# Low halves moved from the Vector engine to GpSimd in two stages, and other places for the pieces of the attention tail

## The chip, the core and the metric

The program runs on one NeuronCore of a Trainium2 chip. Its engines work side by side, each through its own list of instructions in order: TensorE (PE in the rows, with PEld for its weight loads), VectorE (DVE), ScalarE (ACT), GpSimd (POOL) and the queue that issues most transfers (SP). They wait for each other through semaphores. The metric is device time of one execution, in microseconds (us); lower is better. The kernel before takes 3465.18 us, the median of three runs that lie between 3463.68 and 3468.54.

## The reference, cut to what matters

Two layers of an encoder for 512 tokens of width 1024, all in float32:

```
for l in range(2):
    h = hybrid_mixer(x, ...)            # 8 differential heads (two softmax maps each) and 8
                                        # 2-D neighbourhood heads, concatenated, times w_out
    x = layer_norm(alpha * x + h)
    f = peer_ffn(x, ...)                # product-key retrieval, below
    x = layer_norm(alpha * x + f)

peer_ffn:  q  = x @ wq                              # 8 heads, two halves of 128
           s1, s2 = scores against 2 x 128 keys     # top 16 of each, then top 16 of the sums
           g  = softmax(top scores);  idx = e1 * 128 + e2
           h  = gelu(x . u_tab[idx]);  out = sum of (g * h) * v_tab[idx]
```

Three quarters of the tokens (384) are not gathered: the kernel multiplies them by all 16384 rows of `u_tab`, weighs the result by a dense matrix of gates (zero where an expert was not picked) and multiplies that by `v_tab`. The last 128 tokens gather their rows.

## The kernel before, in words

Exactness comes from splitting: each float32 operand is stored as a high half (a copy to the type fp32r, made by ACT) and a low half (operand minus high half, one subtraction over 128x2048 values), and each product is three matmuls (`three_pass`): high by high, high by low, low by high. So every block of weights needs an ACT copy and a subtraction before PE may start on it. All streams have two buffers: `raw`, `hi` and `lo` of block n are those of block n-2.

A layer has five stages with a barrier between them: `project`, `attend`, `route`, `gates`, `experts`. The change touches three.

*attend* walks over 64 units (4 tiles of 128 queries by 16 heads, differential and neighbourhood heads mixed). For unit u PE runs the scores of unit u+3, the product with the values of unit u-2 and the transposes of unit u; DVE adds the bias and takes the row maximum (line 731, one instruction for each map) and for a differential head mixes the two maps (lines 741 to 746); ACT takes the exponentials. When the 16 heads of a query tile are done, its tail follows: reading and scaling the heads, transposing them, multiplying by the two halves of `w_out`, adding, layer norm. The tail is cut in pieces, and tables (`PE_SLOTS`, `DVE_SLOTS`, ...) say after which unit, counted from the tile's first, each engine runs each piece. A slot of 16 or more lies among the next tile's units. The second half of `w_out` is loaded into the buffer of the first when `mul_1` has freed it, and is needed by `mul_2`.

*route* has 24 blocks: 8 of `wq` (one for each head, with the key scores) and 16 of u with the product for 384 tokens. DVE does the top-16 selection, one head after the other (`topk`), in about three blocks each. Between its steps (`after`) it makes the low halves of the coming blocks. POOL subtracts indices for a lookup (line 1140, two instructions for each head), which DVE reduces (line 1043).

*gates* builds the gate matrix of the 384 tokens from one-hot matrices and goes on with u blocks: 12 groups, each with 8 steps. In a step DVE writes the one-hot matrices of 4 tokens (four instructions of line 1255, one of line 1258), PE multiplies them (line 1286) and then runs 6 matmuls of the u block. The one-hot buffers are two deep, so DVE may start step u+2 when PE has finished the product of step u. At step 4 DVE also makes the low half of the next block (line 1247). POOL issues four gathers at the stage's start and is idle after them.

Of the kernel before, what the change touches and what calls it, by code (L numbers as in the profile page):

```python
# [516 lines left out]
def attend(nc, l, a, per, diff, qkv, tb, lam, sem, rpb_scratch, parts_scratch):  # L517
# [9 lines left out]
    with ExitStack() as ctx:  # L527
# [31 lines left out]
        turned, moved, summed = sem("a_turned"), sem("a_moved"), sem("a_summed")  # L559
        pow_asked, pow_done = sem("a_pow_asked"), sem("a_pow_done")  # L560
# [87 lines left out]
        def _(pool):  # L648
# [12 lines left out]
            def tail(qt, piece):  # L661
                if piece == "read_diff":
                    pool.wait_ge(pow_asked, 2 * qt + 1)
                    nc.gpsimd.tensor_tensor(ms[:, 1, :], ms[:, 0, :], per["mhalf"][:, 0:NDH],
                                            ALU.pow).then_inc(pow_done, 1)
                if piece == "stats":
                    pool.wait_ge(pow_asked, 2 * qt + 2)
                    nc.gpsimd.tensor_tensor(rs[:, 1:2], rs[:, 0:1], per["mhalf"][:, 0:1],
                                            ALU.pow).then_inc(pow_done, 1)
# [45 lines left out]
        def _(dve):  # L715
# [39 lines left out]
            def tail(qt, piece):  # L755
# [38 lines left out]
                if piece == "norm":  # L794
                    norm_apply(nc, dve, chain, xt, mv, lnp[:, 0, :], lnp[:, 1, :], rs[:, 1:2], pow_done, 2 * qt + 2)
# [95 lines left out]
def route(nc, l, a, per, xh, xl, picks, stream, tail, hidden_scratch, sem):  # L891
# [8 lines left out]
    SPLITS = [("half", "best")] * 2 + [("half", "best", "keys")] * 6  # L900
# [5 lines left out]
    with ExitStack() as ctx:  # L906
# [108 lines left out]
        def _(dve):  # L1015
# [30 lines left out]
            def topk(j):  # L1046

                due = iter(range(3 + sum(len(q) for q in SPLITS[:j]), BLOCKS + 1))

                def after(step):  # L1050
                    if step in SPLITS[j]:
                        split(next(due))

# [11 lines left out]
                after("half")  # L1065
# [7 lines left out]
                after("best")  # L1073
# [16 lines left out]
                after("keys")  # L1090
# [7 lines left out]
            for n in range(1, 3):  # L1098
                split(n)
# [32 lines left out]
        def _(pool):  # L1132

            for j in range(PH):
                idxf = vf[j % 2][:, :, :].rearrange("p (b f) k -> p b f k", f=2)
                for f in range(2):
                    pool.wait_ge(placed, j + 1)
                    if j >= 1:
# [4 lines left out]
                                            ALU.subtract).then_inc(offset, 1)  # L1143

# [39 lines left out]
def gates(nc, l, a, per, xh, xl, picks, stream, tail, stored, hid_out, gate_scratch, hidden_scratch, sem):  # L1184
# [9 lines left out]
    with ExitStack() as ctx:  # L1194
# [49 lines left out]
        def _(dve):  # L1244
            def split_u(i, k):
                dve.wait_ge(u_split, i * TPI + (GB + k + 1))
                nc.vector.tensor_tensor(u_lo[k % 2][:, :, :], u_raw[k % 2][:, :, :], u_hi[k % 2][:, :, :].bitcast(F32),  # L1247
                                        ALU.subtract).then_inc(u_ready, 1)

# [502 lines left out]
```

## Time and profile before

| | us |
|---|---|
| median of three runs | 3465.18 |
| the profiled execution | 3473.33 |
| its span | 3471.5 |
| PE busy in the span | 3242.8 (93%) |
| DVE busy | 2541.5 (73%) |
| ACT busy | 1238.2 (36%) |
| POOL busy | 882.0 (25%) |

The stages of the second layer in this span: `attend` from 1905 to 2150, `route` from 2150 to 2412, `gates` from 2412 to 2618, `experts` from 2618 to the end. The first layer has the same pattern. Busy is time in which an engine ran an instruction; overlapping instructions count once. A row of the trace gives the start, the duration, the engine, the line, what is written and what is read, and in square brackets the engine's idle time before it and who ended it.

### The profile page before, as it was taken

Reading aid. Unit: us, or ns where it says so; the run is one execution under the profiler, and the core shown is the slowest. Engines: PE = TensorE matmul, PEld = TensorE weight load, DVE = VectorE, ACT = ScalarE, POOL = GpSimd, SP = SyncE. Lnnn points to the kernel's source line nnn. Section 1 sums busy time; section 2 is a strip of 40 time slices with the busy share of each in tenths; the row PEclk is TensorE's granted clock in tenths of the full one; section 3 lists DMA queues with packets and bytes.
Section 4 is the critical chain, followed back from the end, with each engine's and each line's share of the span. In section 5 each row is a group of like instructions: output and inputs, shape, how many; then the busy total and the mean of one; then the engine's idle time right before and its main releaser. Section 6 shows DMA issues by size and latency. Waiting matters only on the chain. (4 is left out here: it accounts for less than half of the span.)

```text
span 3471.5 us, 49403 instructions
## 1 busy us (share of the span) xinstructions
PE 3242.8 (93%) x17110; PEld 2854.6 (82%) x17110; DVE 2541.5 (73%) x5172; ACT 1238.2 (36%) x1716; POOL 882.0 (25%) x624
## 2 busy tenths in 40 slices
PE   6989799899999999999879887998999999999997
PEld 5966589899899999988658665898998999999886
DVE  2166478999688878878721764789996888787787
ACT  2255333344333333333322642333443333333332
POOL 0030001100255545433200200011002555454332
PEclk8989899999999999999989898999999999999999
DMA  7541224445899999989675412244468999998896
GB/s 246 160 113 64 88 85 135 169 181 226 302 356 338 349 328 340 319 308 350 222 229 154 135 39 99 74 146 158 181 236 318 341 362 347 311 343 311 316 350 226
DMA packets 361706, 811.60 MB, mean 234 GB/s; under 512 B 51246, under 2 KB 222766, under 8 KB 327246
## 3 DMA queue, kind: packets, MB, share of 16 engines
q1 hardware_dynamic: 287822, 541.22, 45.5%
q0 software_dynamic: 73728, 268.47, 20.7%
q8 instruction: 78, 1.28, 0.2%
q14 instruction: 78, 0.64, 0.1%
HBM read 718.38 MB, written 99.09 MB: 235 GB/s over the span
## 5 line engine op out<-in xcount | busy, mean ns | idle before, releaser
L221 PE MATMUL o_bank<-v_hi,w_hi 128*128 128x512 f32 x1536 | 599.6, 390 | 10.2 <-DVE w_lo L1526 10.2
L222 PE MATMUL o_bank<-v_lo,w_hi 128*128 128x512 f32 x1536 | 600.6, 391 | 0.0
L223 PE MATMUL o_bank<-v_hi,w_lo 128*128 128x512 f32 x1536 | 600.4, 391 | 0.0
L158 POOL DMA_INDIRECT g_ring<-in_peer_u,g_idx x256 | 363.8, 1421 | 794.0 <-DVE g_ring L168 743.6
L158 POOL DMA_INDIRECT g_ring<-in_peer_v,g_idx x256 | 369.8, 1445 | 508.4 <-DVE x_sb L176 453.9
L221 PE MATMUL h_bank<-x_hi,ws_hi 128*128 128x384 f32 x1152 | 387.1, 336 | 4.5 <-PEq L1194 4.5
L223 PE MATMUL h_bank<-x_hi,ws_lo 128*128 128x384 f32 x1152 | 387.0, 336 | 0.0
L222 PE MATMUL h_bank<-x_lo,ws_hi 128*128 128x384 f32 x1152 | 386.7, 336 | 0.0
L1511 DVE TENSOR_TENSOR v_lo<-v_raw,v_hi 128x2048 fp32r<-128x2048 f32 x128 | 292.9, 2288 | 124.9 <-ACT v_hi L1446 123.0
L168 DVE SCALAR_TENSOR_TENSOR g_ring<-g_ring,x_sb 128x1024 f32<-128x1024 f32 x256 | 306.4, 1222 | 97.8 <-DMA g_ring<-in_peer_u,g_idx 97.3
L176 DVE SCALAR_TENSOR_TENSOR x_sb<-g_ring,g_h,x_sb 128x1024 f32<-128x1024 f32 x256 | 328.4, 1283 | 56.1 <-DMA g_ring<-in_peer_v,g_idx 37.7
L1446 ACT CAST v_hi<-v_raw 128x2048 fp32r<-128x2048 f32 x128 | 244.9, 1913 | 346.7 <-PE o_bank L223 315.1
L221 PEld LDWEIGHTS o_bank<-v_hi,w_hi 128*128 128x128 f32 x1536 | 289.6, 189 | 69.6 <-issue 10.8
L223 PEld LDWEIGHTS o_bank<-v_hi,w_lo 128*128 128x128 f32 x1536 | 289.5, 188 | 60.3
L222 PEld LDWEIGHTS o_bank<-v_lo,w_hi 128*128 128x128 f32 x1536 | 289.5, 188 | 58.9
L221 PE MATMUL r_bank<-x_hi,ws_hi 128*128 128x384 f32 (+1 forms) x768 | 278.1, 362 | 21.6 <-DVE x_lo L252 11.7
L223 PE MATMUL r_bank<-x_hi,ws_lo 128*128 128x384 f32 (+1 forms) x768 | 272.9, 355 | 0.0
L222 PE MATMUL r_bank<-x_lo,ws_hi 128*128 128x384 f32 (+1 forms) x768 | 272.8, 355 | 0.0
L1255 DVE TENSOR_SCALAR onehot<-iota,key1T,gateT 128x128 f32<-128x128 f32 x768 | 213.9, 342 | 34.1 <-PE g_bank L1286 26.4
L1286 PE MATMUL g_bank<-onehot 128*128 128x128 f32 x1536 | 208.4, 279 | 26.9 <-DVE onehot L1258 26.9
L1286 PEld LDWEIGHTS g_bank<-onehot 128*128 128x128 f32 x1536 | 199.2, 194 | 36.6 <-DVE onehot L1258 33.4
L221 PEld LDWEIGHTS h_bank<-x_hi,ws_hi 128*128 128x128 f32 x1152 | 217.2, 189 | 7.7 <-issue 5.1
(187 smaller groups left out, 6014.8 us busy)
## 6 DMA issues: line engine op xcount, KB each, us to landing
ws_raw<-in_uT SPq DMA_DIRECT2D x128, 1024.0 KB
v_raw<-in_peer_v SPq DMA_DIRECT2D x128, 1024.0 KB
gates_T<-gate_stage SPq DMA_DIRECT2D x12, 4096.0 KB, 12.6
g_raw<-gates_T SPq DMA_DIRECT2D x128, 384.0 KB
w_raw<-in_w_in SPq DMA_DIRECT2D x24, 1024.0 KB, 7.4
ws_raw<-hidden_T SPq DMA_DIRECT2D x56, 384.0 KB
w_out_half<-in_w_out SPq DMA_DIRECT2D x8, 2048.0 KB, 7.9
ws_raw<-in_peer_wq SPq DMA_DIRECT2D x16, 1024.0 KB
```

The source lines that it names most:

```text
L158: nc.gpsimd.indirect_dma_start(out=tail.ring[n % RING][:, :], out_offset=None, in_=table.rearrange("l e d -> (l e) d"), in_offset=bass.Ind ...
L168: nc.vector.scalar_tensor_tensor(row, row, 1.0, xt, ALU.mult, ALU.mult, accum_out=tail.h[:, bass.ds(base + j, 1)]).then_inc(tail.used, 1)
L176: nc.vector.scalar_tensor_tensor(xt, tail.ring[j % RING][:, :], tail.h[:, bass.ds(base + j, 1)], xt, ALU.mult, ALU.add).then_inc(tail.used, 1)
L221: nc.tensor.matmul(out, lh, rh, start=start, stop=False)
L222: nc.tensor.matmul(out, lh, rl, start=False, stop=False)
L223: return nc.tensor.matmul(out, ll, rh, start=False, stop=stop)
L1255: nc.vector.tensor_scalar(A[u % 2][:, t, :], iota[:, :], key1[:, bass.ds(col, 1)], gate[:, bass.ds(col, 1)], ALU.is_equal, ALU.mult)
L1286: ins = nc.tensor.matmul(bank[u % 4][:, t * NK:(t + 1) * NK], A[u % 2][:, t, :], B[u % 2][:, t, :], start=True, stop=True)
L1446: nc.scalar.copy(v_hi[k][:, :, :], v_raw[k][:, :, :]).then_inc(v_split, 1)
L1511: nc.vector.tensor_tensor(v_lo[k][:, :, :], v_raw[k][:, :, :], v_hi[k][:, :, :].bitcast(F32), ALU.subtract).then_inc(v_ready, 1)
```

## The change

In *route* and *gates* the subtraction that makes the low half is issued by POOL and not by DVE. POOL's program in *route* takes two or three subtractions ahead of each head's pair for the lookup, in a fixed order; the first three blocks (`FIRST_SPLITS`) stay with DVE. In *gates* POOL makes all twelve, behind its four gathers. In *attend* the tables get other numbers, the power that POOL takes for the heads gets a semaphore pair of its own, and the piece `read_diff`, which overwrites the buffer that `mul_3` of the tile before reads, waits for it.

```
-        PE_SLOTS = {"turn_na": 20, "turn_diff": 22, "mul_0": 24, "mul_1": 25, "mul_2": 29, "mul_3": 30}
+        PE_SLOTS = {"turn_na": 20, "turn_diff": 23, "mul_0": 26, "mul_1": 27, "mul_2": 30, "mul_3": 31}
-        DVE_SLOTS = {"read_diff": 18, "read_na": 20, "gain": 20, "add_0": 28, "add_1": 33, "stats": 33, "norm": 34}
+        DVE_SLOTS = {"read_diff": 18, "read_na": 20, "gain": 21, "add_0": 30, "add_1": 35, "stats": 37, "norm": 39}
-        SP_SLOTS = {"mul_1": 25}
+        SP_SLOTS = {"mul_1": 27}
...
                 if piece == "read_diff":
                     dve.wait_ge(o_read[0], qt + 1)
+                    if qt >= 1:
+                        dve.wait_ge(hid, 2 * qt)
...
-    SPLITS = [("half", "best")] * 2 + [("half", "best", "keys")] * 6
+    FIRST_SPLITS = 3
+    SPLITS = [2, 2, 3, 3, 3, 3, 3, 3]
...
-                after("half")
...
-                after("best")
...
-                after("keys")
...
+            def split(n):
+                pool.wait_ge(hi_done, n + 1)
+                pool.wait_ge(lo_done, n)
+                nc.gpsimd.tensor_tensor(wl[n % 2][:, :, :], raw[n % 2][:, :, :],
+                                        wh[n % 2][:, :, :].bitcast(F32), ALU.subtract).then_inc(lo_done, 1)
+
+            n = FIRST_SPLITS
             for j in range(PH):
+                for _ in range(SPLITS[j]):
+                    split(n)
+                    n += 1
...
-                        if u == GU // 2:
-                            split_u(i, k + 1)
...
+            for g in range(1, NGH + 1):
+                pool.wait_ge(u_split, GB + g + 1)
+                nc.gpsimd.tensor_tensor(u_lo[g % 2][:, :, :], u_raw[g % 2][:, :, :], u_hi[g % 2][:, :, :].bitcast(F32),
+                                        ALU.subtract).then_inc(u_ready, 1)
```

POOL in *route* and *gates*, first before and then after. `ws_lo` is the low half, `place_off` the lookup's subtraction, `g_ring` the gathered rows.

```order
L1140 TENSOR_TENSOR place_off<-half_idx_f,best_ab_f 128x1024 x16
L906 UNCONDITIONAL_BRANCH
L1272 UNCONDITIONAL_BRANCH
L158 DMA g_ring<-in_peer_u,g_idx 128x1024 x4
L1194 UNCONDITIONAL_BRANCH
```

```order
L1132 TENSOR_TENSOR ws_lo<-ws_raw,ws_hi 128x2048 x3
L1145 TENSOR_TENSOR place_off<-half_idx_f,best_ab_f 128x1024 x2
L910 UNCONDITIONAL_BRANCH
L1271 UNCONDITIONAL_BRANCH
L158 DMA g_ring<-in_peer_u,g_idx 128x1024 x4
L1277 TENSOR_TENSOR ws_lo<-ws_raw,ws_hi 128x2048 x12
L1200 UNCONDITIONAL_BRANCH
```

The first rows of the second piece are the last head's; each head now has such a pair of rows, so a low half may stand behind a `place_off` that waits for DVE.

PE in *attend*, around the pieces `mul_1` and `mul_2` of the first query tile (`Hb<-w_out_half`, four matmuls each; `S` are scores, `O` values, `Tb` transposes), first before and then after.

```order
L883 MATMUL Hb<-w_out_half,heads_outT 128x512 x4
L817 MATMUL S<-k_diff_parts,q_diff_parts 128x512 x2
L839 MATMUL O<-nv,probsT 128x64 x4
L828 MATMUL Tb<-ident,probs 128x128 x4
L817 MATMUL S<-nkT,q_na_rows 128x512
L839 MATMUL O<-dv,probsT 128x64 x4
L828 MATMUL Tb<-ident,probs 128x128 x4
L817 MATMUL S<-nkT,q_na_rows 128x512
L839 MATMUL O<-nv,probsT 128x64 x4
L828 MATMUL Tb<-ident,probs 128x128 x4
L817 MATMUL S<-k_diff_parts,q_diff_parts 128x512 x2
L839 MATMUL O<-dv,probsT 128x64 x4
L828 MATMUL Tb<-ident,probs 128x128 x4
L883 MATMUL Hb<-w_out_half,heads_outT 128x512 x4
```

```order
L886 MATMUL Hb<-w_out_half,heads_outT 128x512 x4
L820 MATMUL S<-nkT,q_na_rows 128x512
L842 MATMUL O<-nv,probsT 128x64 x4
L831 MATMUL Tb<-ident,probs 128x128 x4
L820 MATMUL S<-k_diff_parts,q_diff_parts 128x512 x2
L842 MATMUL O<-dv,probsT 128x64 x4
L831 MATMUL Tb<-ident,probs 128x128 x4
L820 MATMUL S<-k_diff_parts,q_diff_parts 128x512 x2
L842 MATMUL O<-nv,probsT 128x64 x4
L831 MATMUL Tb<-ident,probs 128x128 x4
L886 MATMUL Hb<-w_out_half,heads_outT 128x512 x4
```

Between `mul_1`, which releases the load, and `mul_2`, which needs it, stand three units where four stood.

DVE in *attend*, from the end of one query tile's additions into the next tile (`x_sb<-x_sb,Hb` is `add_1`, `bn_st` to `ln_rs` is `stats`, the pair with `ln_params` is `norm`, `rowsum_inv` to `heads_ms` is `read_diff`; `probs` are the units' own), first before and then after.

```order
L788 SCALAR_TENSOR_TENSOR x_sb<-x_sb,Hb 128x512
L259 BN_STATS bn_st<-x_sb 128x6 x2
L261 BN_AGGR bn_mv<-bn_st 128x2
L263 TENSOR_SCALAR ln_rs<-bn_mv 128x1
L731 ISA probs,rowmax<-S,na_toeplitz 128x512
...
L746 SCALAR_TENSOR_TENSOR probs<-probs,map_factor 128x512
L268 SCALAR_TENSOR_TENSOR x_sb<-x_sb,bn_mv,ln_params 128x1024
L271 SCALAR_TENSOR_TENSOR x_sb<-x_sb,ln_rs,ln_params 128x1024
L763 RECIPROCAL rowsum_inv<-rowsum 128x8
L766 TENSOR_TENSOR heads_out<-O,rowsum_inv 128x512
L771 TENSOR_TENSOR heads_outT<-heads_out 128x512
L773 TENSOR_REDUCE heads_ms<-heads_outT 128x8
```

```order
L764 RECIPROCAL rowsum_inv<-rowsum 128x8
L767 TENSOR_TENSOR heads_out<-O,rowsum_inv 128x512
L774 TENSOR_TENSOR heads_outT<-heads_out 128x512
L776 TENSOR_REDUCE heads_ms<-heads_outT 128x8
L778 TENSOR_SCALAR heads_ms<-heads_ms 128x8
L732 ISA probs,rowmax<-S,t_toeplitz 128x512
...
L791 SCALAR_TENSOR_TENSOR x_sb<-x_sb,Hb 128x512
...
L259 BN_STATS bn_st<-x_sb 128x6 x2
...
L268 SCALAR_TENSOR_TENSOR x_sb<-x_sb,bn_mv,ln_params 128x1024
L271 SCALAR_TENSOR_TENSOR x_sb<-x_sb,ln_rs,ln_params 128x1024
```

Before, the sum, the statistics, the norm and the next tile's first read lie within two units; after, the read comes first and the others follow over the next five.

## Rows read from the trace of the kernel before

**Rows 1.** Windows of route and gates: start:end, length, busy by engine, PEclk, DMA.
```profile
2321.90:2348.20 26.30, 25.36 (x147) 24.93 (x146) 25.71 (x114) 8.34 (x9) 3.87 (x3) 1.00 0.48 166
2421.00:2437.50 16.50, 15.77 (x114) 15.45 (x114) 15.60 (x42) 7.27 (x11) 0.00 (x0) 1.00 0.28 97
```
**Rows 2.** Timeline of ACT in route, PE's waits of that stage (total, times, longest).
```profile
2348.73 0.49 ACT L988 ACTIVATE r_hid<-r_bank 128x384 f32<-128x384 f32 x1 [3.11 <-PE r_bank L223]
...
2369.61 0.49 ACT L988 ACTIVATE r_hid<-r_bank 128x384 f32<-128x384 f32 x1 [3.67 <-PE r_bank L223]
2369.99 1.89 ACT L976 CAST ws_hi<-ws_raw 128x2048 fp32r<-128x2048 f32 x1
2374.99 0.49 ACT L988 ACTIVATE r_hid<-r_bank 128x384 f32<-128x384 f32 x1 [3.11 <-PE r_bank L223]
...
PE r_bank L1180 <- DVE g_gate L1125: 3.7, 1, 3.7
```
**Rows 3.** Lines 1247, 1140 and 675: ns min/median/max, starts, forms.
```profile
L1247 DVE TENSOR_TENSOR ws_lo<-ws_raw,ws_hi x24: 2278/2284/2289, 692.3 to 2606.7; 128x2048 fp32r<-128x2048 f32 x24
L1140 POOL TENSOR_TENSOR place_off<-half_idx_f,best_ab_f x32: 1932/1939/2391, 476.5 to 2402.6; 128x1024 f32<-128x1024 f32 x32
L675 POOL TENSOR_TENSOR na_toeplitz<-na_toeplitz,win_mask x16: 2071/2206/2585, 189.3 to 1934.7; 128x896 f32<-128x896 f32 x16
```
**Rows 4.** DVE instructions beside POOL: line 746, and two of the timeline.
```profile
L746 DVE SCALAR_TENSOR_TENSOR probs<-probs,map_factor x64: 750/752/2535, 184.5 to 2103.5; 128x512 f32<-128x512 f32 x64
...
1925.03 0.65 DVE L743 SCALAR_TENSOR_TENSOR map_factor<-map_factor,lam_work,rowsum 128x1 f32<-128x1 f32 x1
...
2400.75 2.43 DVE L1107 TENSOR_TENSOR best_vals<-best_vals,gate_sum 128x512 f32<-128x512 f32 x1
```
**Rows 5.** Timeline of gates: ACT and DVE at a group's start, then step 4.
```profile
2433.47 1.90 ACT L1309 CAST ws_hi<-ws_raw 128x2048 fp32r<-128x2048 f32 x1
2433.97 1.12 DVE L1255 TENSOR_SCALAR onehot<-iota,key1T,gateT 128x128 f32<-128x128 f32 x4 [0.21 <-PE g_bank L1286]
...
2438.68 1.05 PE L1286 MATMUL g_bank<-onehot 128*128 128x128 f32 x8
2439.47 2.29 DVE L1247 TENSOR_TENSOR ws_lo<-ws_raw,ws_hi 128x2048 fp32r<-128x2048 f32 x1
2440.61 1.05 PE L1286 MATMUL g_bank<-onehot 128*128 128x128 f32 x8
2443.44 1.16 PE L1286 MATMUL g_bank<-onehot 128*128 128x128 f32 x8 [0.73 <-DVE onehot L1258]
2445.49 1.05 PE L1286 MATMUL g_bank<-onehot 128*128 128x128 f32 x8
```
**Rows 6.** Groups by line: two DVE forms with a scalar, with mean ns.
```profile
L1553 DVE TENSOR_SCALAR x_sb<-x_sb 128x1024 f32<-128x1024 f32 x2 | 1.4, 687 | 0.0
L1127 DVE TENSOR_SCALAR g_place<-g_place,layer_base 128x128 f32<-128x128 f32 x2 | 0.6, 278 | 0.0
```
**Rows 7.** Waits in attend, layer 2: total, times, longest.
```profile
PE S L817 <- DVE rowmax L731: 8.7, 3, 3.8
```
**Rows 8.** Transfers and products of `w_out`: landing times, and three rows of the timeline.
```profile
DMA to landing us min/median/max: 7.6/7.9/9.5
...
1998.24 5.40 PE L883 MATMUL Hb<-w_out_half,heads_outT 128*128 128x512 f32 x8 [1.96 <-DMA w_out_half<-in_w_out]
2045.78 0.41 SPq L615 DMA_DIRECT2D w_out_half<-in_w_out  x1
...
2053.61 3.70 PE L883 MATMUL Hb<-w_out_half,heads_outT 128*128 128x512 f32 x8
```
**Rows 9.** Window behind a 3.8 us wait of PE: PE busy, PEclk, DMA.
```profile
2074.00:2076.00 2.00, 2.00 (x10) 0.50 0.00 0
```
**Rows 10.** Timeline at attend's end: the third tile's norm, the fourth tile's products.
```profile
2118.81 1.28 DVE L271 SCALAR_TENSOR_TENSOR x_sb<-x_sb,ln_rs,ln_params 128x1024 f32<-128x1024 f32 x1 [0.50 <-POOL ln_rs L668]
...
2127.70 9.32 PE L883 MATMUL S<-w_out_half,heads_outT 128*128 128x512 f32 x16 [0.77 <-ACT heads_outT L709]
```

More of the change, by code:

```diff
@@ L568, in attend @@
         AHEAD, BEHIND = 3, 2
-        PE_SLOTS = {"turn_na": 20, "turn_diff": 22, "mul_0": 24, "mul_1": 25, "mul_2": 29, "mul_3": 30}
-        ACT_SLOTS = {"turn_na": 22, "turn_diff": 24}
-        DVE_SLOTS = {"read_diff": 18, "read_na": 20, "gain": 20, "add_0": 28, "add_1": 33, "stats": 33, "norm": 34}
-        POOL_SLOTS = {"read_diff": 18, "stats": 33}
-        SP_SLOTS = {"mul_1": 25}
+        PE_SLOTS = {"turn_na": 20, "turn_diff": 23, "mul_0": 26, "mul_1": 27, "mul_2": 30, "mul_3": 31}
+        ACT_SLOTS = {"turn_na": 22, "turn_diff": 25}
+        DVE_SLOTS = {"read_diff": 18, "read_na": 20, "gain": 21, "add_0": 30, "add_1": 35, "stats": 37, "norm": 39}
+        POOL_SLOTS = {"read_diff": 18, "stats": 37}
+        SP_SLOTS = {"mul_1": 27}
         def head(u):
@@ L662, in tail @@
                 if piece == "read_diff":
-                    pool.wait_ge(pow_asked, 2 * qt + 1)
+                    pool.wait_ge(rms_asked, qt + 1)
                     nc.gpsimd.tensor_tensor(ms[:, 1, :], ms[:, 0, :], per["mhalf"][:, 0:NDH],
-                                            ALU.pow).then_inc(pow_done, 1)
+                                            ALU.pow).then_inc(rms_done, 1)
                 if piece == "stats":
-                    pool.wait_ge(pow_asked, 2 * qt + 2)
+                    pool.wait_ge(pow_asked, qt + 1)
                     nc.gpsimd.tensor_tensor(rs[:, 1:2], rs[:, 0:1], per["mhalf"][:, 0:1],
@@ L775, in tail @@
                     nc.vector.tensor_scalar(ms[:, 0, :], ms[:, 0, :], 1.0 / HD, EPS, ALU.mult,
-                                            ALU.add).then_inc(pow_asked, 1)
+                                            ALU.add).then_inc(rms_asked, 1)
                 if piece == "gain":
-                    dve.wait_ge(pow_done, 2 * qt + 1)
+                    dve.wait_ge(rms_done, qt + 1)
                     chain.done(nc.vector.tensor_tensor(d, d, ms[:, 1, :, None].to_broadcast([P, NDH, HD]), ALU.mult))
@@ L1046, in topk @@
             def topk(j):
[L1048 to L1052, printed above, removed]
                 s, best = sc[j], sv[:, j * TT:(j + 1) * TT, :]
@@ L1097, in _ @@
             x_low(nc, dve, bank, xh, xl, xh_done, xl_done, range(6, 2 * TT))
-            for n in range(1, 3):
+            for n in range(1, FIRST_SPLITS):
                 split(n)
@@ L1143, in _ @@
                                             ALU.subtract).then_inc(offset, 1)
+            assert n == BLOCKS + 1
         @block.tensor
@@ L1244, in _ @@
         def _(dve):
[L1245 to L1248, printed above, removed]
             def onehots(i, k, u, free):
```

3 lines of the change are left out of this document (2 added, 1 removed).

## The prediction

> **What bounds the kernel now.** I read the page first (PE is busy for 93% of the span), then the windows by stage, the waits of each stage, and the timeline around the longest. *experts* and *project* are not touched. In *route* PE and DVE are both full: one head of the top-16 selection takes 26.3 us, with PE busy 25.4 and DVE 25.7 [rows 1]. In *gates* a group takes 16.5, PE 15.8, DVE 15.6 [rows 1]. In both, PE does the work that sets the pace and waits once in each period for DVE. In *attend* PE sets the pace too, and waits where DVE has several pieces of the tail together, 8.7 us in three waits, the longest 3.8 [rows 7].
>
> **Route.** PE hands ACT a finished tile every (2369.61 - 2348.73) / 5 = 4.18 us, and once in a head the step is 2374.99 - 2369.61 = 5.38: 1.2 us are lost because DVE's low half comes late [rows 2]. The pattern stands for five heads of a layer (the others have the longer `wq` blocks, with slack), so 6.0 us a layer can go. DVE loses 22 subtractions of 2.28 us [rows 3] and has slack then; what is late next could be POOL. A subtraction of 2048 values does not occur on POOL in this trace. From 1.93 us for 1024 it would be 3.9, from 2.07 for 896 it would be 4.7, from that line's slowest, 2.59, it would be 5.9 [rows 3]. I take 4.7: that line subtracts nothing, but like the new one it streams two inputs that change along the row for nearly as long. The high half is ready 1.89 + 0.38 = 2.3 us after a block's last tile [rows 2]; 2.3 + 4.7 = 7.0 is under the 8.4 that the next block lasts. Behind a head's pair of 3.9 the next low half is ready at 2.3 + 4.7 + 3.9 + 4.7 = 15.6, under 16.7. With 5.2 or less for one PE never waits; from 5.7 on the old wait is back. The placement could also stop on `place_off`, which waits for the selection; but that is done in some 20 us of a head's 25 now, so it is early. At the stage's end the last pair stands behind the last low half: 2.3 + 4.7 + 3.9 = 10.9 after the block before the last, 2.5 after the last product. PE already waits 3.7 there [rows 2], so this costs between 0 and 2.5; I take 0.8. Route: -(6.0 - 0.8) x 2 = -10.4 us, bounds -12 and +2.
>
> **Gates.** PE's steps are 1.93 us apart (2438.68, 2440.61), the one after the subtraction 2.83, the next 2.05 [rows 5]: 0.90 + 0.12 = 1.0 us lost in each of 24 groups. Removing 2.2 us of DVE would give all of it, 24 us, if POOL's work did not touch DVE. It does. An instruction of DVE with two inputs from SBUF takes 0.75 us alone and up to 2.54 while POOL runs, another 2.43 [rows 4]: about 1.8 us more for 512 values. Line 1258 is of that kind and size. ACT's copy ends 1.40 us after the start of DVE's step 2 (2433.97 to 2435.37) [rows 5], so POOL starts at 1.5 and runs for 4.7 + 0.4 to 6.6 on that clock. DVE's step 3 begins at 1.93, its line 1258 at 2.97, and ends at 2.97 + 2.5 = 5.5. PE wants it at 0.88 + 2 x 1.93 + 0.05 = 4.8 at the latest (the product of step 2 starts 2.81 after the DVE step that feeds it). So PE waits 0.7 to 0.8 and the restart costs the 0.12 again. Step 4's line 1258 begins at 6.45 and meets POOL's last 0.2 us, which costs nothing. What goes is 0.1 of 1.0 us in a group: the wait changes its name from a DVE subtraction to a DVE comparison slowed by POOL. Gates: -2.4 us. Bounds: -24 if DVE is not slowed; +14 if POOL takes 5.9 and slows step 4 too (0.6 more in each group).
>
> The Trainium skill, SBUF — State Buffer, "Who interferes with whom", has it that a DVE instruction with two SBUF inputs contends with a GpSimd instruction that reads SBUF, and that one in a 2-port mode, which `tensor_scalar` can enter, is blocked wholly. By the first part the trace agrees (0.75 to 2.54). By the second the four instructions of line 1255 would stand still for as long as POOL runs; that is a rival below. The Trainium skill, GPSIMD Engine Reference, section 3.1, puts a two-input add of 2048 values at 4497 ns; the sum would be the same by it.
>
> **Attend.** Three pieces count.
> (a) `w_out`: the load lands 7.6 to 9.5 us after its issue [rows 8]. Before, the four units between `mul_1` and `mul_2` cover just that: 2053.61 - 2045.78 = 7.8 us, 1.96 for a unit, and in one of three places PE waits 1.96 for it [rows 8]. With three units each of six waits gets 2.0 longer: +12 us. A wait of that length is followed by a lower clock: the four matmuls behind it take 5.40 and not 3.60 to 3.70 [rows 8]. Five places get this 1.8 anew: +9. Bounds +12 (no fall of the clock) and +24. No other work can cover it, since PE's row holds `mul_2` next.
> (b) The transition to the next tile, twice in a layer: 3.8 us of wait [rows 7], then some 4.6 us at half the clock (three windows of 2 us, from 2072 to 2078; the granted clock of the middle one is 0.50, that is 1.2 GHz) [rows 9], 2.3 us lost. DVE's pieces come to 9.6 us; spread over six units, in each of which DVE has some 0.6 us to spare, they still make PE wait in two places, by my count 1.3 us each, and in half of the cases the clock falls for it. Gain 3.0 of 6.1, four times: -12. Bounds 0 and -24.
> (c) The end of the stage: before, the third tile's norm (2 x 1.28 + 0.50 of waiting) stands on DVE ahead of the fourth tile's heads, and PE starts their product only at 2127.70 [rows 10]. After, the norm comes behind them: -2.7 a layer, -5.4.
> The added wait of `read_diff` for `mul_3` holds DVE until PE is through with it, one unit before; what queues behind it are the maxima of the units ahead, which PE needs 4 us later: nothing. Attend: +21 - 12 - 5.4 = +3.6, bounds -17 and +19.
>
> **The sum.** -10.4 - 2.4 + 3.6 = -9.2 us. The profiled execution took 3473.33 us around a span of 3471.5, so it would take 3464.1. The median of the runs lies 8.2 below that execution, and the same difference made there gives 3465.2 - 9.2 = 3456.0.
>
> **Rivals.**
> A. *The one-hot comparisons are not slowed enough to matter.* The stretched rows have POOL adding line after line without a pause; one POOL instruction in a group may fall better. Then gates gives up to 24 us: 3465 - 10 - 24 + 4 = 3435. Against it: 2.43 beside a single pair as well [rows 4].
> B. *GpSimd stops line 1255 too* (the other side). Place: the four one-hot instructions of steps 3 and 4 in each group. Line 743, with one value a row, goes to 0.65 beside POOL [rows 4]; if each of the eight takes 0.3 us more, DVE is 2.2 us later by step 4 and PE pays it in 24 groups: +53, together 3509. It decides from 0.05 us for each, where it eats the gain. For it: a scalar form at 687 ns for 1024 values runs two values a cycle [rows 6], the mode in question. Against it: with a pointer scalar 128 values take 278 ns [rows 6], which fits one value a cycle better, and line 1255 has two such scalars.
> C. *The load of `w_out` decides attend*: (a) at its full 24 and (b) at half, +24 - 6 - 5 = +13: 3465 - 10 - 2 + 13 = 3466, no change. For it: every number of (a) is a row; (b) rests on my count.
> D. *POOL is too slow in route* (5.9 us): the old wait stays, 3456 + 10 = 3466, and gates loses 14 more in the worst case.
> E. *The transitions lose their waits wholly* and the clock stays up: (b) -24, 3444.
>
> **Chances.** Forecast 0.40 (own range 3449 to 3463), A 0.12, B 0.10, C 0.14, D 0.08, E 0.16. About 0.2% (7 us) is what a measurement of this kernel can tell from no change. Faster by more: most of the forecast's case, A and E, 0.55. Within: C, D and the rest of the forecast's, 0.27. Slower: B and the bad ends of C and D, 0.18. The range that leaves out B and the better half of A: 3438 to 3474.
>
> **What would show it.** In route: POOL's `ws_lo` at 4.5 to 5 us, ACT's tile steps all near 4.2, no PE wait on the low half. In gates: line 1258 with a slow case of about 2.4 us once in a group, PE's step 3 waiting 0.7 to 0.8, line 1255 unchanged; groups of 16.4. In attend: three waits of PE on the load in each layer, 2 to 4 us, with the clock at 0.50 behind them; the 3.8 us waits on the maxima gone or split in two. I am wrong if POOL's subtraction is over 5.5 us, if line 1255 lengthens, or if groups come down to 15.5.

## The result, and the profile after

The changed kernel takes 3523.76 us (median of four runs, 3521.94 to 3530.11) against 3465.57 for the kernel before in the same session: a ratio of 1.0169, 95% interval 1.0153 to 1.0186, 58 us slower. The forecast was 3456.0 with a range of 3438 to 3474. The rival that came closest is B (3509), which had a chance of 0.10.

The windows of the changed kernel by stage, from the first instruction of PE in one stage to the first in the next: attend, route and gates of layer 1, then of layer 2.

```profile
178.60:409.80 231.20, 198.66 (x1056) 140.43 (x1056) 144.00 (x356) 111.00 (x264) 36.39 (x28) 0.94 0.29 83
409.80:669.90 260.10, 245.48 (x1322) 228.60 (x1322) 214.80 (x914) 92.15 (x111) 133.23 (x39) 0.97 0.39 131
669.90:918.60 248.70, 210.33 (x1344) 205.89 (x1345) 209.35 (x475) 85.75 (x133) 60.37 (x16) 0.90 0.42 162
...
1936.90:2168.80 231.90, 202.27 (x1057) 144.06 (x1058) 144.31 (x356) 111.36 (x264) 35.97 (x28) 0.93 0.29 83
2168.80:2428.40 259.60, 245.99 (x1321) 229.23 (x1321) 214.96 (x914) 92.15 (x111) 133.25 (x39) 0.96 0.39 131
2428.40:2669.50 241.10, 204.93 (x1344) 200.49 (x1345) 207.05 (x475) 85.79 (x133) 59.51 (x16) 0.93 0.43 167
```

The kernel before, same marks (attend of both layers, then route and gates of layer 2).

```profile
180.80:418.80 238.00, 207.77 (x1057) 148.57 (x1057) 145.77 (x356) 112.91 (x264) 36.27 (x28) 0.88 0.28 81
...
1910.10:2149.80 239.70, 207.78 (x1057) 147.90 (x1058) 145.86 (x356) 112.83 (x264) 36.00 (x28) 0.90 0.27 80
2149.80:2414.00 264.20, 246.96 (x1322) 227.72 (x1322) 220.68 (x936) 91.97 (x111) 32.20 (x17) 0.97 0.39 129
2414.00:2619.00 205.00, 192.12 (x1344) 187.43 (x1345) 185.73 (x487) 85.80 (x132) 2.87 (x3) 0.99 0.51 197
```

| us, both layers | before | after | difference | forecast |
|---|---|---|---|---|
| attend | 477.7 | 463.1 | -14.6 | +3.6 |
| route | 528.6 | 519.7 | -8.9 | -10.4 |
| gates | 410.4 | 489.8 | +79.4 | -2.4 |
| the rest, not touched | 2054.8 | 2048.6 | -6.2 | 0 |
| span | 3471.5 | 3521.2 | +49.7 | -9.2 |

The spans are those of the two profiled executions. That of the kernel before lies 8 us above its median, so they differ by less than the medians do, and a few us of each row are the scatter of one execution (see *attend* below).

So two stages got faster and one ate far more than they gave. In gates PE's busy time grew by 30.8 us though it runs the same matmuls: the clock column, 0.99 in both layers before, fell to 0.90 and 0.93. The other 48.6 us are waits.

The line of PE's product in gates (busy, mean ns, idle before), first before and then after, and below it POOL's new subtraction and the one-hot lines of DVE (ns min/median/max); the last line is line 1255 of the kernel before, with its mean of 342 ns (448 at most).

```profile
L1286 PE MATMUL g_bank<-onehot 128*128 128x128 f32 x1536 | 208.4, 279 | 26.9 <-DVE onehot L1258 26.9
...
L1289 PE MATMUL g_bank<-onehot 128*128 128x128 f32 x1536 | 225.1, 294 | 75.5 <-DVE onehot L1259 75.5
```

```profile
L1277 POOL TENSOR_TENSOR ws_lo<-ws_raw,ws_hi x24: 4536/4779/4796, 674.5 to 2649.4; 128x2048 fp32r<-128x2048 f32 x24
L1256 DVE TENSOR_SCALAR onehot<-iota,key1T,gateT x768: 328/341/4811, 668.1 to 2663.3; 128x128 f32<-128x128 f32 x192
L1259 DVE TENSOR_TENSOR onehot<-iota,key2T x192: 673/683/690, 669.1 to 2663.5; 128x512 f32<-128x512 f32 x192
...
L1255 DVE TENSOR_SCALAR onehot<-iota,key1T,gateT 128x128 f32<-128x128 f32 x768 | 213.9, 342 | 34.1 <-PE g_bank L1286 26.4
```

PE waited 26.9 us for the one-hots before and 75.5 after. POOL's price is what the prediction took (4.7). But line 1256, of 341 ns, has a case of 4811 ns, about POOL's whole instruction. There are 24 such cases, one for each of POOL's 24 subtractions; their median is 4290 ns, and every one ends within 0.1 us of the end of POOL's instruction. Line 1259, which the prediction had stretched, is never over 690. The timeline of a group shows why.

```profile
2450.21 0.69 DVE L1259 TENSOR_TENSOR onehot<-iota,key2T 128x512 f32<-128x512 f32 x1
...
2450.64 4.67 POOL L1277 TENSOR_TENSOR ws_lo<-ws_raw,ws_hi 128x2048 fp32r<-128x2048 f32 x1 [13.86 <-ACT ws_hi L1312]
...
2451.11 5.06 DVE L1256 TENSOR_SCALAR onehot<-iota,key1T,gateT 128x128 f32<-128x128 f32 x4 [0.21 <-PE g_bank L1289]
2451.95 1.05 PE L1289 MATMUL g_bank<-onehot 128*128 128x128 f32 x8
...
2456.09 0.68 DVE L1259 TENSOR_TENSOR onehot<-iota,key2T 128x512 f32<-128x512 f32 x1
2456.82 1.16 PE L1289 MATMUL g_bank<-onehot 128*128 128x128 f32 x8 [2.77 <-DVE onehot L1259]
```

When POOL starts, DVE is in line 1259 of the step before and ends it on time, at 2450.90. Its next instruction, the first of the next step's four, does not move until POOL is through at 2455.31: the four last 5.06 us, 3.94 more than the 1.12 that they need, and end at 2456.17. When this step's line 1259 starts, POOL is done. So line 1259 is spared because it comes first, and then it is POOL that stands: in the 20 groups in which it starts 0.24 to 0.37 us before the end of a line 1259, its instruction takes 4.66 to 4.80 us, in the other four 4.54 to 4.58. PE stands 2.77 us, and behind it come three windows whose clock column reads 0.75, 0.50 (1.2 GHz) and 0.90:

```profile
2455.00:2457.00 2.00, 0.18 (x1) 0.18 (x2) 2.00 (x7) 0.00 (x0) 0.32 (x1) 1.00 0.00 0
2457.00:2459.00 2.00, 2.00 (x13) 2.00 (x14) 2.00 (x8) 0.59 (x1) 0.00 (x0) 0.75 0.00 0
2459.00:2461.00 2.00, 2.00 (x10) 2.00 (x9) 1.02 (x3) 0.00 (x0) 0.00 (x0) 0.50 0.00 0
2461.00:2463.00 2.00, 2.00 (x15) 2.00 (x14) 1.47 (x5) 0.98 (x2) 0.00 (x0) 0.90 0.00 0
```

In a mean over 24 groups: 48.6 / 24 = 2.0 us more waiting and 30.8 / 24 = 1.3 us lost to the clock.

### The profile page after: what moved, and what is told of

The parts are those of the page before. It is cut to its first block and busy times, and to the rows that moved or that the text cites. A ratio compares the mean times of both kernels' runs of the same rounds, so it can differ in the third digit from the quotient of the medians.

```text
span 3521.2 us, 49421 instructions
## 1 busy us (share of the span) xinstructions
PE 3252.1 (92%) x17110; PEld 2872.5 (82%) x17110; DVE 2571.8 (73%) x5104; ACT 1234.8 (35%) x1716; POOL 1203.0 (34%) x692
## 3 DMA queue, kind: packets, MB, share of 16 engines
q8 instruction: 78, 1.28, 0.1%
## 5 line engine op out<-in xcount | busy, mean ns | idle before, releaser
L1449 ACT CAST v_hi<-v_raw 128x2048 fp32r<-128x2048 f32 x128 | 244.9, 1914 | 365.1 <-PE o_bank L223 333.8
L1256 DVE TENSOR_SCALAR onehot<-iota,key1T,gateT 128x128 f32<-128x128 f32 x768 | 308.1, 463 | 68.3 <-PE g_bank L1289 60.5
L1289 PE MATMUL g_bank<-onehot 128*128 128x128 f32 x1536 | 225.1, 294 | 75.5 <-DVE onehot L1259 75.5
L1132 POOL TENSOR_TENSOR ws_lo<-ws_raw,ws_hi 128x2048 fp32r<-128x2048 f32 x44 | 203.4, 4622 | 241.6 <-ACT ws_hi L980 241.6
L1289 PEld LDWEIGHTS g_bank<-onehot 128*128 128x128 f32 x1536 | 216.3, 208 | 84.5 <-DVE onehot L1259 74.8
```

The source lines that it names most:

```text
L1132: nc.gpsimd.tensor_tensor(wl[n % 2][:, :, :], raw[n % 2][:, :, :], wh[n % 2][:, :, :].bitcast(F32), ALU.subtract).then_inc(lo_done, 1)
L1256: nc.vector.tensor_scalar(A[u % 2][:, t, :], iota[:, :], key1[:, bass.ds(col, 1)], gate[:, bass.ds(col, 1)], ALU.is_equal, ALU.mult)
L1289: ins = nc.tensor.matmul(bank[u % 4][:, t * NK:(t + 1) * NK], A[u % 2][:, t, :], B[u % 2][:, t, :], start=True, stop=True)
L1449: nc.scalar.copy(v_hi[k][:, :, :], v_raw[k][:, :, :]).then_inc(v_split, 1)
```

## The experiments

### Each part alone

Four kernels take over one or two of the three stages' edits, word for word, and leave the others as before.

> The kernel before with the one change that GpSimd makes the low halves of u in the gate stage. My theory: the whole loss of the change is here. Per layer, from the first product of g_bank to the first of h_bank, the changed kernel took 248.7 and 241.1 us against 205.4 and 205.0 before, +79.4 together, 48.6 of it waits of PE on the one-hots (75.5 against 26.9) and the rest a lower clock behind them. So +79 us, a median near 3545, and an instruction of the one-hot line of 4.8 us once in each group. Rival (the prediction's forecast: only the two-input comparison is stretched): -2 us, 3463. Second rival: part of the loss came from the other two edits, which leave PE colder or POOL behind when the gate stage begins; then the two gate stages take clearly less than 79 more, under 60.

> The kernel before with the one change that GpSimd makes the low halves in routing. My theory, from the stages of the changed kernel: 260.1 and 259.6 us against 264.4 and 264.2 before, so -9 us in all, median near 3456.5; the waits on the low half (9.8 us in 12) gone, the wait before the last transposes up from 7.3 to 12.2 in two. Rival: the stop seen in the gate stage holds here too, and the top-16 selection gets slower by GpSimd's 4.6 us for each block; then a head would need 25.7 - 3 x 2.3 + 3 x 4.6 = 32.6 us of DVE and the stage would be some 30 us longer in each layer.

> The kernel before with the new places of attention's tail pieces and the semaphores that go with them. My theory, from the stages of the changed kernel: 231.2 and 231.9 us against 238.0 and 239.7, so -14.5 us, median near 3451: the waits on the maxima (17.8 us) and on the heads (11.7) nearly gone, those on the load of w_out up from 2.9 to 15.3, on ACT's copies from 4.8 to 11.4. Rival (the prediction's term): +3.6 us, 3469, since each of six waits on w_out lowers the clock for four matmuls.

> The changed kernel with the low halves of u back on DVE in the gate stage. My theory: the parts add up, -9.0 - 14.5 = -23.5 us and some 2 to 5 from the stages between, median near 3440. Rival: the gate stage of before profits from what the stage ahead leaves (clock, DMA, POOL); then it is not 205 us a layer here and the sum is over 3446.

| | median | against before (3467.05) | ratio, 95% |
|---|---|---|---|
| gates alone | 3542.04 | +75.0 | 1.0207 to 1.0235 |
| route alone | 3458.73 | -8.3 | 0.9967 to 0.9987 |
| attend alone | 3462.56 | -4.5 | 0.9983 to 1.0002 |
| route and attend | 3446.51 | -20.5 | 0.9926 to 0.9953 |

The loss is all in gates: its two stages take 246.8 and 244.3 us there, 80.7 more than before, without any help from the other edits. The rival that put part of the loss on the other edits, under 60 us here, is out. Route alone is what its stages said, and the rival's 30 us more in each layer do not come. Attend alone is less sure: its trace has the two stages at 232.7 and 229.0 (16.0 less), but its median gained only 4.5 (14.5 expected), and on top of route the same edit gained 12.2. Part of the gap stands in the same trace: its gate stages, which this edit does not touch, take 207.7 and 208.1 us, 5.4 more than before, and why stays open. Route and attend together were expected near 3440; at 3446.51 their gate stages take 205.3 and 203.9, as before, so the miss is not there.

Why does the same kind of subtraction help in route? There mostly the selection runs beside it. DVE and POOL in the changed kernel's route, layer 2 (the matching instructions in between, all alike, are left out), and then three groups of lines of that stage:

```profile
2320.47 4.59 DVE L1064 TENSOR_TENSOR half_idx_f<-half_idx_f,place_rank 128x128 f32<-128x128 f32 x1
...
2328.27 4.62 POOL L1132 TENSOR_TENSOR ws_lo<-ws_raw,ws_hi 128x2048 fp32r<-128x2048 f32 x1 [3.35 <-ACT ws_hi L980]
...
2328.39 0.27 DVE L1034 FIND_INDEX8 best_idx<-best_vals,cand 128x8 uint32<-128x112 f32 x1
...
2330.16 0.81 DVE L1037 MAX8 best_vals<-topk_work 128x8 f32<-128x112 f32 x4
```

```profile
L1059 DVE TENSOR_TENSOR cand<-half_vals 128x256 f32<-128x256 f32 x8 | 20.1, 2518 | 0.0
L1055 DVE CAST half_idx_f<-half_idx 128x128 f32<-128x128 uint32 x8 | 13.3, 1662 | 0.3
L1040 DVE FIND_INDEX8 half_idx<-half_vals,topk_work 128x8 uint32<-128x128 f32 x64 | 16.9, 286 | 0.0
```

The same lines of the kernel before:

```profile
L1061 DVE TENSOR_TENSOR cand<-half_vals 128x256 f32<-128x256 f32 x8 | 3.4, 420 | 0.0
L1057 DVE CAST half_idx_f<-half_idx 128x128 f32<-128x128 uint32 x8 | 1.8, 227 | 0.3
L1036 DVE FIND_INDEX8 half_idx<-half_vals,topk_work 128x8 uint32<-128x128 f32 x64 | 16.9, 285 | 0.0
```

`MAX8`, `FIND_INDEX8`, `MATCH_REPLACE8` and the short load that goes with the last two, some 140 of the 164 us that DVE worked in this stage before, low halves apart, run at their old speed in the middle of POOL's instruction: 216 `FIND_INDEX8` of both layers lie wholly inside one, and none is over 293 ns, inside or outside. The candidate sums go from 420 to 2518 ns in the mean and the cast from 227 to 1662, and line 1064, 4.59 us in the first row, takes 0.29 otherwise: they are stopped as in gates, and two of the three read two inputs from SBUF. DVE's busy time in the stage falls only from 220.7 to 214.96, though 22 x 2.29 = 50.4 us of subtractions left it; some 45 us came back as standing. Route had room for that, since PE's waits there fell all the same; gates had none.

### What is stopped, and how to escape it

Three of the four start from the changed kernel, the third from route and attend alone. The edit of the first:

```
-   nc.vector.tensor_scalar(A[u % 2][:, t, :], iota[:, :], key1[:, bass.ds(col, 1)],
-                           gate[:, bass.ds(col, 1)], ALU.is_equal, ALU.mult)
+   nc.vector.scalar_tensor_tensor(A[u % 2][:, t, :], iota[:, :], key1[:, bass.ds(col, 1)],
+                                  gate[:, bass.ds(col, 1)].to_broadcast([P, NK]), ALU.is_equal, ALU.mult)
```

> The changed kernel with the four one-hot instructions of a step (line 1256) in another form: the gate value is a second input read from SBUF, broadcast along the row, and no longer a second scalar. Theory 1: what stops the line for the whole of GpSimd's instruction belongs to its form with scalars only; with two inputs it is slowed like line 746 of before (752 ns to 2535), which lost 1.8 us to an instruction of 2.2. Then DVE loses some 0.8 x 4.7 = 3.8 us in a group instead of 4.7, in four to six pieces none of which is over 1.2 us, and the two gate stages come to some 450 us instead of 490: median near 3485. Rival: the stop does not depend on the form; one instruction in each group is again some 4.8 us, and the time stays at 3524.

Measured: 3533.25 us (1.0179 to 1.0213), gate stages of 244.9 and 246.6, where theory 1 had 3485 and some 450 together. Theory 1 falls:

```profile
L1256 DVE SCALAR_TENSOR_TENSOR onehot<-iota,key1T,gateT x768: 335/344/4648, 671.3 to 2668.4; 128x128 f32<-128x128 f32 x192
```

The second input changes nothing: again 24 instructions stand, with a median of 4377 ns. So there are no two kinds, a stretched one and a stopped one. The 2535 ns of line 746 [rows 4], which I had read as slower streaming, is 1.8 us of standing behind a POOL instruction of 2.1, seen through a long instruction: in the trace of the kernel before all six cases of over 2.5 us, and both of line 1107, end 0.54 to 0.55 us after the POOL instruction that ran when they started.

The second and third copy `iota` into a free PSUM bank:

```
+   nc.vector.tensor_copy(pi[:, 0:NK], iota[:, :]).then_inc(pi_done, 1)
+   dve.wait_ge(pi_done, 1)
...
-   nc.vector.tensor_scalar(A[u % 2][:, t, :], iota[:, :], ...
+   nc.vector.tensor_scalar(A[u % 2][:, t, :], pi[:, 0:NK], ...
-   nc.vector.tensor_tensor(B[u % 2][:, :, :], iota[:, None, :].to_broadcast([P, GT, NK]), ...
+   nc.vector.tensor_tensor(B[u % 2][:, :, :], pi[:, None, 0:NK].to_broadcast([P, GT, NK]), ...
```

> The changed kernel with iota copied once a stage into a free PSUM bank; both one-hot lines of the gate stage read it there, GpSimd still makes the low halves of u. Theory 1: the stop is one of the way to SBUF that DVE shares with GpSimd, and an instruction whose row of values comes from PSUM escapes it, as attention's line 732 does (676 to 692 ns, never longer, though GpSimd runs beside it). Then no one-hot instruction is over 1 us, DVE has 15.6 - 2.3 = 13.3 us of work in a group of 16.4 plus the price of reading PSUM, PE's waits on the one-hots (75.5 us) are nearly gone, a gate stage takes some 195 us, and the kernel 3524 - 79 - 20 = 3425. Rival: DVE's output and the scalars still go through SBUF, so the line is stopped all the same and the time stays at 3524.

> The same copy of iota in PSUM, but with the low halves of u on DVE as before (and the changed routing and attention). It prices reading PSUM alone. If an instruction of 128 values costs 60 ns more from PSUM than from SBUF, DVE has 32 x 0.06 = 1.9 us more in a group, over the 16.5 that it has, and the gate stages are longer by 12 x 1.0 us each: 3446.5 + 24 = 3470. If it costs nothing, 3446. Both theories of the other kernel expect the same here.

Measured: 3423.09 us with POOL's subtractions (0.9859 to 0.9892), 3467.88 with DVE's (0.9994 to 1.0013). Gate stages 192.1 and 192.2 us in the first, 212.4 and 212.3 in the second. The first, the one-hot lines and PE's product, then DVE right beside POOL's 4.57 us:

```profile
L1258 DVE TENSOR_SCALAR onehot<-iota_bank,key1T,gateT x768: 393/401/414, 672.0 to 2563.4; 128x128 f32<-128x128 f32 x192
L1261 DVE TENSOR_TENSOR onehot<-iota_bank,key2T x192: 672/680/685, 673.3 to 2563.8; 128x512 f32<-128x512 f32 x192
```

```profile
L1293 PE MATMUL g_bank<-onehot 128*128 128x128 f32 x1536 | 206.2, 278 | 8.8 <-DVE onehot L1261 8.8
```

```profile
2461.39 4.57 POOL L1281 TENSOR_TENSOR ws_lo<-ws_raw,ws_hi 128x2048 fp32r<-128x2048 f32 x1 [12.42 <-ACT ws_hi L1316]
...
2461.74 0.68 DVE L1261 TENSOR_TENSOR onehot<-iota_bank,key2T 128x512 f32<-128x512 f32 x1
2462.38 1.37 DVE L1258 TENSOR_SCALAR onehot<-iota_bank,key1T,gateT 128x128 f32<-128x128 f32 x4
```

This settles it. Nothing of the arithmetic, the output or the scalars changed, only where the row of 128 values is read, and no instruction of 768 is over 414 ns. The rival is excluded. PE waits 8.8 us instead of 75.5, and POOL no longer stands either: its 24 subtractions take 4.56 to 4.60 us. The price of PSUM is 401 - 341 = 60 ns for an instruction of line 1258 and nothing for one of line 1261 (680 against 683). Where DVE also has the subtraction this price is a loss, as the second kernel shows: +21.4 us on 3446.5, of which its trace has 15.5 in the gate stages. The two edits are worth it only together: added to route and attend one by one they cost 77 us (3523.76) and 21.

The Trainium skill, SBUF — State Buffer, "Who interferes with whom", says that DVE and GpSimd share one pair of SBUF ports, that whichever starts first has it for the whole instruction, and that a DVE instruction with at most one SBUF input, outside the 2-port modes, does not contend. The traces agree on what contends, 4811 ns from SBUF and 414 at most from PSUM, and on the first comer where line 1259 is that; but in three groups the row of line 1256 begins 0.05 to 0.17 us before POOL's, and it stood all the same. The Trainium skill, VectorE: DVE Perf Modes, "Why PSUM operands drop a tier", says that a PSUM operand keeps an instruction out of the 2-port mode. That fits the 401 against 341 ns and the stop that is gone.

The fourth cuts POOL's instruction:

```
+   for q in range(4):
+       if q:
+           pool.wait_ge(ab_done, (g - 1) * GU + 3 + q)
+       cs = slice(2 * q, 2 * q + 2)
+       ins = nc.gpsimd.tensor_tensor(u_lo[g % 2][:, cs, :], u_raw[g % 2][:, cs, :], ...
```

> The changed kernel with GpSimd's subtraction of 2048 values in the gate stage cut into four of 512, the second to fourth started each behind a further one-hot pair of DVE. Theory 1: DVE stands for as long as GpSimd works, whatever the size of the pieces: it has 13.3 us of its own and 4.7 of standing in a group, 18.0 against the 16.5 of PE, so the stages take 12 x 18.1 = 217 us each, against 249 and 241 in one lump: 3524 - 56 = 3468. No one-hot instruction is over 1.6 us. Rival: a stop costs a fixed price for each GpSimd instruction beside its length; then four pieces cost as much or more than one: 3524 or over.

Measured: 3466.32 us (0.9989 to 1.0009), stages of 212.8 and 212.0. One of its ten executions took 11254.13 us, for which the record has no reason; the other nine lie between 3458.74 and 3468.51, with a median of 3465.86.

```profile
2434.52 2.06 DVE L1256 TENSOR_SCALAR onehot<-iota,key1T,gateT 128x128 f32<-128x128 f32 x4
2434.68 1.31 POOL L1281 TENSOR_TENSOR ws_lo<-ws_raw,ws_hi 128x512 fp32r<-128x512 f32 x1 [1.53 <-DVE onehot L1259]
...
2437.24 1.16 PE L1294 MATMUL g_bank<-onehot 128*128 128x128 f32 x8 [0.15 <-DVE onehot L1259]
```

A piece of 1.31 us costs DVE 2.06 - 1.10 = 0.96, so four cost nearly as much standing as one lump (3.9). There is no fixed price on top, and the rival is out. But the lump is gone: PE's waits on the one-hots are 29.9 us against 75.5, in the second layer none over 0.4 behind the stage's first product, and a matmul of its product takes 282 ns in the mean, against 294 after and 279 before. Of the 79 us that the change lost in gates, 65 go though DVE still stands for nearly as long: what cost them was mainly not the standing as such but its coming in one piece, longer than what PE has in store.

### Does it need a reading GpSimd?

Route and attend as changed, gates as before, and in each group one instruction of POOL more:

```
+   nc.gpsimd.memset(junk[:, :, :], 0.0)          # the fill, 1536 values
+   nc.gpsimd.tensor_copy(junk[:, :, :], iota[:, None, :].to_broadcast([P, 12, NK]))   # or the copy
```

> Changed attention and routing, gate stage as before (3446.5 us) with DVE making the low halves, and one GpSimd instruction more in each group at the place of its subtraction: it fills a tile of 1536 values that nobody reads, so it writes SBUF and reads nothing. Theory 1: DVE's one-hots stop while GpSimd reads; a fill stops nothing, no instruction of the one-hot line is over 0.4 us and the time stays within 3 us of 3446.5. Rival: any work of GpSimd on SBUF stops them for its length; DVE has 15.6 us of its own in a group and the fill's 1.5 to 3.5 on top, so PE loses 0.6 to 2.6 in each of 24 groups: 3461 to 3509.

> The same with a GpSimd instruction that copies: it reads iota twelve times over and writes 1536 values that nobody reads, one input in place of the subtraction's two. Theory 1 (it reads, so it stops the one-hots for its length, of some 2 to 3.5 us): 24 x (15.6 + 2 to 3.5 - 16.5) = +26 to +62, 3473 to 3509. Rival: only an instruction with two inputs needs the shared way; then it stays within 3 us of 3446.5.

Measured: 3451.28 us with the fill and 3463.9 with the copy, against 3446.51. Stages of gates 207.4 and 207.2, 211.6 and 211.9, against 205.3 and 203.9. Of the fill:

```profile
L1287 POOL MEMSET junk<- 128x1536 f32 x24 | 33.3, 1389 | 342.6 <-ACT ws_hi L1321 342.6
```

```profile
L1263 DVE TENSOR_SCALAR onehot<-iota,key1T,gateT x768: 327/339/1625, 672.3 to 2595.5; 128x128 f32<-128x128 f32 x192
```

The prediction of theory 1 for the fill fails: a GpSimd instruction that reads nothing stops line 1263 too, up to 1625 ns. Its rival misses the time (3461 at least), though it is right on the stop: the fill costs 4.8 us, 5.4 in the gate stages of its trace, since it is short and in most groups 0.5 to 0.6 us of its 1.39 are over when DVE comes. The copy, 1667 ns, stops the first one-hot for up to 1547 ns and costs 17.4 (14.3 in the gate stages), short of the 26 that I expected; its rival, that two inputs are needed, is out. Whether a fill also stops a DVE instruction with two inputs wasn't tried.

### Attention

Both start from the kernel with `iota` in PSUM and POOL's subtractions.

```
-   PE_SLOTS = {"turn_na": 20, "turn_diff": 23, "mul_0": 26, "mul_1": 27, "mul_2": 30, "mul_3": 31}
+   PE_SLOTS = {"turn_na": 20, "turn_diff": 23, "mul_0": 26, "mul_1": 27, "mul_2": 31, "mul_3": 32}
```

> The kernel with iota in PSUM (3423.1 us), and in attention mul_2 and mul_3 one unit later (31 and 32 instead of 30 and 31), so that four units again lie between mul_1, which frees the half of w_out, and mul_2, which needs the next. Theory 1 (term (a) of the prediction): the six waits on the load, 15.3 us together, go back to some 3 and nothing else gets longer: 3423 - 12 = 3411, a little less if the clock stays up behind them. Rival: PE only waits elsewhere, as it does for the maxima and the heads when DVE's pieces come nearer to the next tile; then 3420 to 3426.

> The kernel with iota in PSUM, with attention as it was before; routing and gate stage as changed. It measures attention's edit again, since the runs so far disagree on it: by stages of the traces it gained 6.7 and 7.8 us a layer, by medians -4.5 us alone and -12 on top of routing. Theory 1 (the stages): 3423 + 13 = 3436. Theory 2 (the prediction's term, +3.6 for the edit): 3419.

Measured: 3413.42 us (0.9838 to 0.9865) with the later `mul_2`, 3431.55 (0.9891 to 0.9921) with the old attention, against 3423.09. PE's waits in attend of layer 2: the kernel that both start from, then the one with the later `mul_2`.

```profile
PE Hb L886 <- DMA w_out_half<-in_w_out: 8.0, 3, 2.9
...
PE Tb L831 <- ACT probsT L696: 6.0, 11, 1.0
```

```profile
PE Tb L831 <- ACT probsT L696: 7.5, 12, 1.0
...
PE Hb L886 <- DMA w_out_half<-in_w_out: 1.6, 2, 1.3
```

Theory 1 of the first holds: one unit more of cover gives 9.7 us (12 expected). Over both layers the waits on the load fall from 16.5 to 4.1 us, and they do not come back elsewhere but for 3 us on ACT's copies and 2 on the heads, against which those on DVE's maps fall by 4. This is the fastest version, 52 us (1.5%) under the kernel before and 110 under the changed one. The second puts attention's edit at -8.5 us. Four pairs now give -4.5, -12.2, -18.3 (the change against gates alone) and -8.5: a gain, of about 11 in the mean, but its size stays open to within some 6 us. The traces narrow it: the two attend stages take 470.7 to 477.7 us in the four with the old attention (mean 473.8) and 461.7 to 469.1 in the nine with the changed one, that of the later `mul_2` left out (mean 465.2), so -8.6.

## Why the prediction was wrong

**Gates** is the step that failed: -2.4 forecast, +79.4 in the trace, +75 by the runs. The prediction said that line 1258 would be stretched to 2.5 us once in a group, that line 1255 would be unchanged, and that PE would wait 0.7 to 0.8. What the runs showed: the first instruction of line 1256 that meets POOL stands until POOL is done, 4.3 us in the median and 4.8 at most, and PE waits 2.9 in the median of these waits. In route and in the kernel with two inputs it is other lines, so it goes by who comes while POOL runs and where it reads, not by the line. The working had two errors. I took the rows of 2535 and 2431 ns [rows 4] for a rate, more per value, where they are a stop for as long as POOL's instruction lasts. And I exempted line 1255 by its 278 ns for 128 values [rows 6], as too slow to be in the mode of two values a cycle. The line is stopped all the same, and with its row in PSUM it takes 60 ns more, so the duration of so short an instruction was no evidence.

Rival B named the right line, "GpSimd stops line 1255 too", and priced it wrong: 0.3 us for each of eight instructions, which it put at 2.2 for DVE in a group (8 x 0.3 is 2.4), where one instruction pays 3.9 in the mean. And it set PE's loss equal to DVE's; 1.3 of PE's 3.3 us in a group is the clock behind the wait, which neither the forecast nor B had for gates though [rows 9] stood there for attend.

**Route** held in its mechanism, -8.9 against -10.4. POOL's subtraction is 4588 to 4734 ns (4.7 taken), and the step between tiles is even now:

```profile
2371.66 0.49 ACT L992 ACTIVATE r_hid<-r_bank 128x384 f32<-128x384 f32 x1 [1.86 <-PE r_bank L223]
2375.82 0.49 ACT L992 ACTIVATE r_hid<-r_bank 128x384 f32<-128x384 f32 x1 [3.67 <-PE r_bank L223]
```

The step is 4.16 here and at each of the six from the tile at 2350.86 to that at 2375.82; the 5.38 of [rows 2] is gone. The stage's end was mis-sized, 6.12 us of waiting against 3.7 [rows 2], so 2.4 and not 0.8, and mostly for a reason that I had not seen: the last `place_off` is done at 2419.86, but DVE, stopped by it and by the last low half, takes up the second of them only at 2421.7, 1.8 us later.

```profile
2414.47 6.13 DVE L1113 TENSOR_TENSOR pick<-best_vals,gate_sum 128x64 f32<-128x64 f32 x8
2416.04 3.82 POOL L1145 TENSOR_TENSOR place_off<-half_idx_f,best_ab_f 128x1024 f32<-128x1024 f32 x2
2420.53 2.33 DVE L1047 TENSOR_REDUCE pick<-place_off 128x64 f32<-128x1024 f32 x2
```

Eight instructions that took 219 ns each before last 6.13 us. That DVE would be early with each head was right by too large a sum: the working freed 50 us of DVE and did not know of the 45 that came back.

**Attend** had the wrong sign, +3.6 against -14.6 in the trace and -4.5 to -18.3 by the runs. Term (a), the waits for `w_out`, held in its first half: 15.3 us in both layers against 2.9 before, +12.4 where +12 was forecast. Its second half, +9 for the clock, came only in small part. Behind four of the six waits the product takes 3.70, as behind the one of 2.25 us below, where the window reads 1.00; behind two it takes 5.40, one more than before, so +1.7.

```profile
2128.91 5.40 PE L886 MATMUL Hb<-w_out_half,heads_outT 128*128 128x512 f32 x8 [2.93 <-DMA w_out_half<-in_w_out]
```

```profile
2077.49 3.70 PE L886 MATMUL Hb<-w_out_half,heads_outT 128*128 128x512 f32 x8 [2.25 <-DMA w_out_half<-in_w_out]
```

```profile
2077.00:2079.00 2.00, 1.51 (x4) 0.80 (x5) 0.70 (x1) 0.67 (x2) 0.00 (x0) 1.00 0.27 66
```

I had built it on one row, the 5.40 us at 1998.24 [rows 8]. Over the nine traces with the changed attention 29 of 54 such waits, of 2.15 to 3.00 us, have a product of 5.1 to 6.8 us behind them, so it is a matter of about every second one, not of each.

Terms (b) and (c) were too small. The waits on the maxima fell from 17.8 us to 2.3 (b), those on the heads from 14.2 to 7.5: -6.7 for (c), which had -5.4 (its 2.7 a layer is less than the 2 x 1.28 + 0.50 = 3.1 beside it). But waits on ACT's copies and on DVE's maps, for which no term stood, grew from 4.8 to 11.4 and from 8.8 to 12.3. So over both stages PE's waits stayed the same (58.7 us before, 59.0 after, the one at the next stage's start left out), and its busy time fell by 14.6. The gain of this trace is all clock, 0.88 and 0.90 to 0.94 and 0.93. The likely reason is that the waits of 3.8 and 5.8 us were turned into waits under 3 (the one at the stage's start apart); no run tests that by itself. And some 6 us of the 14.6 would be the scatter of single executions, since the traces together give -8.6.

## What to carry to other kernels

GpSimd is no free helper of VectorE: before work is moved to it, ask of each VectorE instruction that will run beside it where it reads its rows. One that reads two rows from SBUF, or casts a row or compares it with a scalar there, stood here until the GpSimd instruction was over (2.28 us of VectorE were exchanged for 3.9 of standing); the one-hots with their row in PSUM, and the max and match instructions, did not. A small constant row that many instructions read can be put in a free PSUM bank, here for 60 ns a reader at most, and that turned a loss of 58 us into a gain of 42.

Where an engine feeds PE through two buffers, as DVE does here, a delay in one piece cost more than nearly the same delay in four (79 us against 14): the wait itself, and the clock behind it.

## What the runs showed of the hardware

- A subtraction of 2048 values takes GpSimd 4.5 to 4.8 us (2.28 on VectorE), and the TENSOR_SCALAR that meets it goes from 341 ns to 4290 in the median and 4811 at most, the SCALAR_TENSOR_TENSOR from 344 to 4377 and 4648.
- GpSimd stands for VectorE too: 4.66 to 4.80 us where it starts within a TENSOR_TENSOR with its rows in SBUF, 4.54 to 4.58 where it does not, 4.56 to 4.60 in all cases with that row in PSUM.
- A GpSimd fill of 1389 ns, which reads nothing, stops the TENSOR_SCALAR too (1625 ns).
- With its row in PSUM the TENSOR_SCALAR takes 401 ns and is never stopped (414 at most).
- `MAX8` (279 ns against 278), `FIND_INDEX8` (286 against 285) and `MATCH_REPLACE8` (277 against 275) do not notice GpSimd.
- PE's clock does not fall behind every wait: 1.00 behind 2.25 us in attend, 0.50 some 2 us after a wait of 2.77 in gates. In attend waits of up to 2.87 us had a product of 3.70 us behind them and one of 2.32 had 5.40; what makes the difference stays open.
